# Convolution block: fewer dummy products, nine of sixteen shifted copies on ScalarE, high parts of odd tiles on VectorE

**Trace summary.** How to read it: one execution, slowest core, us unless ns; L and a number is a source line. 1 busy time by engine, 2 the same in 40 slices (tenths; PEclk the granted TensorE clock), 3 DMA queues, 4 the chain that set the end, 5 groups by cost and what they waited for, 6 DMA issues and landing times.

```text
span 1789.7 us, 33395 instructions
## 1 busy us (share of the span) xinstructions
PE 1725.6 (96%) x13720; PEld 1622.5 (91%) x13720; DVE 1222.5 (68%) x2002; ACT 899.9 (50%) x1532; POOL 160.1 (9%) x209
## 2 busy tenths in 40 slices
PE   6999999998999999999999999999999998999998
PEld 5879998897589998999988799999899996699998
DVE  7968786766877666766556468664677657777664
ACT  5556355434854454444455455444544545555452
POOL 5101410100010001000010030001200011020000
PEclk9999999998999999999999999999999998999999
DMA  5315656531045555555534225555455552145553
GB/s 175 107 62 176 235 183 204 168 129 48 2 153 189 185 192 200 177 171 179 191 120 142 95 95 177 177 177 189 142 178 186 189 202 83 52 153 188 187 196 123
DMA packets 76471, 276.37 MB, mean 154 GB/s; under 512 B 8672, under 2 KB 9824, under 8 KB 76192
## 3 DMA queue, kind: packets, MB, share of 16 engines
q1 hardware_dynamic: 75168, 270.57, 45.5%
q0 software_dynamic: 288, 2.30, 0.4%
q10 hardware_dynamic: 864, 1.38, 0.2%
HBM read 273.16 MB, written 1.05 MB: 153 GB/s over the span
## 4 chain that ended last, share of the span: by engine, by line
PE 83%; DVE 12%; ACT 2%; DMA 2%; issue 1%; ACTq 0%; DVEq 0%
PE acc L1927 43%; PE mix L1927 19%; PE acc L1923 5%; PE acc L1924 3%; DVE wl L2206 3%; DVE xl L2218 2%; DVE scr L415 1%; DMA arrived<-in_w 1%; DVE x L2244 1%; PE acc L1947 1%; DVE y L2238 1%; PE mix L2013 1%; DVE scr L409 1%; PE acc L1969 1%; PE mix L813 1%
## 5 line engine op out<-in xcount | busy, mean ns | idle before, releaser
L2206 DVE TENSOR_TENSOR wl<-arrived,wh 128x1024 fp32r<-128x1024 f32 x514 | 636.6, 1240 | 371.6 <-ACT wh L2066 359.7
L2066 ACT ACTIVATE wh<-arrived 128x1024 fp32r<-128x1024 f32 x514 | 541.3, 1059 | 571.1 <-DMA arrived<-in_w 570.3
L1927 PE MATMUL acc<-xh,wh 128*128 128x256 f32 (+1 forms) x1504 | 431.6, 287 | 0.2
L1927 PE MATMUL acc<-xh,wl 128*128 128x256 f32 (+1 forms) x1504 | 428.6, 285 | 0.0
L1927 PE MATMUL acc<-xl,wh 128*128 128x256 f32 (+1 forms) x1504 | 428.4, 285 | 0.0
L1927 PE MATMUL acc<-hx,wh 128*128 128x256 f32 (+1 forms) x1664 | 302.9, 283 | 0.0
L1927 PEld LDWEIGHTS acc<-xh,wh 128*128 128x128 f32 x1504 | 285.9, 190 | 5.1 <-issue 3.4
L1927 PEld LDWEIGHTS acc<-xh,wl 128*128 128x128 f32 x1504 | 286.3, 190 | 0.0
L1927 PEld LDWEIGHTS acc<-xl,wh 128*128 128x128 f32 x1504 | 285.1, 190 | 0.2
L1927 PE MATMUL mix<-xh,wh 128*128 128x256 f32 (+1 forms) x960 | 274.1, 286 | 0.9 <-DVE wl L2206 0.9
L1927 PE MATMUL mix<-xh,wl 128*128 128x256 f32 (+1 forms) x960 | 272.8, 284 | 0.0
(11 more groups left out here) (453 smaller groups left out, 2194.6 us busy)
## 6 DMA issues: line engine op xcount, KB each, us to landing
arrived<-in_w SPq DMA_DIRECT2D x514, 512.0 KB, 3.3
scr<-in_cmp_w POOLq DMA_DIRECT2D x1, 2048.0 KB, 8.9
x<-in_x ACTq DMA_DIRECT2D x4, 272.0 KB, 6.8
out<-x SPq DMA_DIRECT2D x8, 128.0 KB, 1.7
par<-in_par ACTq DMA_DIRECT2D x1, 235.0 KB, 7.2
scr<-in_positions POOLq DMA_DIRECT2D x1, 128.0 KB, 6.9
scr<-in_cmp_w POOLq DMA_DIRECT2D x1, 32.0 KB, 10.0
scr<-in_w_gate POOLq DMA_DIRECT2D x1, 32.0 KB, 2.1
```

Of the source, the lines that this page charges most:

```text
L1927: ins = nc.tensor.matmul(bank(name, t)[:, 0:L - c], w_part[:, h.slot, w], v_part[:, k, c:], start=(k == 0 and w_part is wh and v_part is h ...
L2066: nc.scalar.activation(wh[:, h.slot, :], raw(h.slot), ACT.Copy).then_inc(w_hi, 1)
L2206: nc.vector.tensor_tensor(wl[:, h.slot, :], raw(h.slot), wh[:, h.slot, :].bitcast(F32), ALU.subtract).then_inc(w_lo, 1)
```

**Starting point.**

| what | value |
|---|---|
| time, median of 3 runs | 1794.88 us (1792.03 to 1795.09) |
| time of the profiled execution | 1791.46 us |
| its span | 1789.7 us |
| mean granted clock of TensorE | 0.984 |
| busy: TensorE, VectorE, ScalarE, GpSimd | 96%, 68%, 50%, 9% |
| granted clock in the stretch 97 to 103 us | 0.72 |
| granted clock in the stretch 112 to 114 us | 0.50 |

**Reference program.**

```python
def conformer_conv_module(h, w_in, b_in, w_dw, b_dw, ln_g, ln_b, w_out):
    a, g = jnp.split(h @ w_in + b_in, 2, axis=-1)
    u = a * jax.nn.sigmoid(g)
    u = lax.conv_general_dilated(
        u, w_dw[:, None, :].astype(u.dtype), window_strides=(1,),
        padding=[(CONV_WIDTH - 1, 0)], dimension_numbers=('NWC', 'WIO', 'NWC'),
        feature_group_count=D_MODEL) + b_dw          # CONV_WIDTH = 31, D_MODEL = 1024
    uf = u.astype(jnp.float32)
    mu = jnp.mean(uf, axis=-1, keepdims=True)
    var = jnp.mean(jnp.square(uf - mu), axis=-1, keepdims=True)
    uf = (uf - mu) * lax.rsqrt(var + LN_EPS) * ln_g.astype(jnp.float32) + ln_b.astype(jnp.float32)
    u = jax.nn.silu(uf).astype(h.dtype)
    return u @ w_out
```

**Patch.** The number of dummy products drops from 10 to 2 ahead of the last product of the mean, from 10 to 4 ahead of the variance, from 3 to 1 ahead of the spread, and from 6 to 3 ahead of `conv_out`. ScalarE makes nine instead of six of the sixteen shifted copies in chunks 0 to 6, and six as before in the last. The high parts of the odd tiles of `hh` are made by VectorE instead of ScalarE, and VectorE's scaled, high and low parts are put in another order.

```diff
--- before.py
+++ after.py
@@ -269,8 +269,11 @@
         ctap = scr[:, _o + 2 * SHIFTS * (SEQ + REACH) + 32:_o + 2 * SHIFTS * (SEQ + REACH) + 288].rearrange("p (j i g) -> p j i g", j=KD, i=TAPS // SHIFTS)
         c_u, c_diag, c_pe = sem("c_u"), sem("c_diag"), sem("c_pe")
         c_xa, c_xd = sem("c_xa"), sem("c_xd")
-        ACT_COPIES = [(0, g) for g in range(SHIFTS)] + [(1, 0), (1, 1)]
-        DVE_COPIES = [(s, g) for s in range(SHIFTS) for g in range(SHIFTS) if (s, g) not in ACT_COPIES]
+        COPIES = [(s, g) for s in range(SHIFTS) for g in range(SHIFTS)]
+
+        def act_share(j):
+            return 9 if j < KD - 1 else 6
+
         c_g, c_s, c_v, c_mu, c_d, c_sq, c_var, c_root, c_z, c_w, c_pad = (
             sem(n) for n in ("c_g", "c_s", "c_v", "c_mu", "c_d", "c_sq", "c_var", "c_root", "c_z", "c_w", "c_pad"))
 
@@ -321,24 +324,24 @@
                     ins.then_inc(c_pe, 1)
                 if j >= 2:
                     if j == KD + 1:
-                        still(10)
+                        still(2)
                     pe.wait_ge(c_v, j - 1)
                     ins = nc.tensor.matmul(mix[0][:, 0:SEQ], ones[:], cv[:, j - 2, :], start=(j == 2), stop=(j == KD + 1))
             ins.then_inc(c_mu, 1)
-            still(10)
+            still(4)
             for j in range(KD):
                 pe.wait_ge(c_sq, j + 1)
                 for b in range(2):
                     s = META + P * b
                     ins = nc.tensor.matmul((stat, mix[1])[b][:, 0:1], sq[:, j, s:s + P], ones[:, 0:1], start=(j == 0), stop=(j == KD - 1))
             ins.then_inc(c_var, 1)
-            still(3)
+            still(1)
             pe.wait_ge(tok_rec, 1)
             for b in range(2):
                 s = SPREAD + META + P * b
                 ins = nc.tensor.matmul(stat[:, s:s + P], tok_inv[:, b:b + 1].to_broadcast([P, P]), ident[:], start=True, stop=True)
             ins.then_inc(tok_spread, 1)
-            still(6)
+            still(3)
             opening([("conv_out", t) for t in range(4)], hh, hl, META, (m_hi, 0), (m_lo, 0))
             gemm("conv_out", hh, hl, META, None, first=4)
 
@@ -348,7 +351,7 @@
                 act.wait_ge(c_u, j + 1)
                 if j >= 2:
                     act.wait_ge(c_pe, j - 1)
-                for s, g in ACT_COPIES:
+                for s, g in COPIES[:act_share(j)]:
                     ins = nc.scalar.activation(cx[32 * s:32 * s + 32, j % 2, g, :], cu[32 * g:32 * g + 32, j, s:s + SEQ + REACH], ACT.Copy)
                 ins.then_inc(c_xa, 1)
 
@@ -379,8 +382,11 @@
             for j in range(KD):
                 act.wait_ge(c_z, j + 1)
                 nc.scalar.activation(cv[:, j, :], cv[:, j, :], ACT.Silu, scale=col("ln_g", j), bias=col("ln_b", j)).then_inc(c_w, 1)
-                act.wait_ge(c_w, j + 1)
-                nc.scalar.activation(hh[:, j, META:], cv[:, j, :], ACT.Copy).then_inc(m_hi, 1)
+                if j % 2 == 0:
+                    act.wait_ge(c_w, j + 1)
+                    if j:
+                        act.wait_ge(m_hi, j)
+                    nc.scalar.activation(hh[:, j, META:], cv[:, j, :], ACT.Copy).then_inc(m_hi, 1)
             for m in range(KD):
                 residual(1, m, "conv_out")
 
@@ -411,7 +417,7 @@
                 dve.wait_ge(c_u, j + 1)
                 if j >= 2:
                     dve.wait_ge(c_pe, j - 1)
-                for s, g in DVE_COPIES:
+                for s, g in COPIES[act_share(j):]:
                     ins = nc.vector.tensor_copy(cx[32 * s:32 * s + 32, j % 2, g, :], cu[32 * g:32 * g + 32, j, s:s + SEQ + REACH])
                 ins.then_inc(c_xd, 1)
                 if j == 0:
@@ -431,12 +437,29 @@
             dve.wait_ge(c_root, 1)
             nc.vector.reciprocal(tok_inv[:, 0:2], tok_root[:, 0:2]).then_inc(tok_rec, 1)
             dve.wait_ge(tok_spread, 1)
-            for j in range(KD):
+
+            def scaled(j):
                 dve.wait_ge(c_sq, j + 1)
                 nc.vector.tensor_tensor(cv[:, j, :], cv[:, j, :], spread(META), ALU.mult).then_inc(c_z, 1)
-                if j:
-                    low(j - 1)
-            low(KD - 1)
+
+            def high(j):
+
+                dve.wait_ge(c_w, j + 1)
+                dve.wait_ge(m_hi, j)
+                nc.vector.tensor_copy(hh[:, j, META:], cv[:, j, :]).then_inc(m_hi, 1)
+
+            for j in range(4):
+                scaled(j)
+            for j in (4, 6):
+                high(j - 3)
+                scaled(j)
+                scaled(j + 1)
+            for j in (4, 6):
+                low(j - 4)
+                low(j - 3)
+                high(j + 1)
+            for j in range(4, KD):
+                low(j)
             for m in range(KD):
                 tail(1, m, "conv_out", BASE["conv_out"] + m)
```

**Estimate beforehand.** TensorE was taken as the engine without gaps in the convolution's loop, with everything behind it a chain. Savings of 5.0 us, 3.6 net after the loop's cost, less 0.4 for the clock, gave 1791.7 us, range 1788.5 to 1795.0.

**Outcome.** The kernel needs nearly the same time, 0.17% less.

| | before | changed |
|---|---|---|
| median, 22 runs each | 1794.99 us (1791.88 to 1801.72) | 1791.43 us (1787.87 to 1798.28) |
| ratio to before | | 0.9983, 95% interval 0.9976 to 0.9991 |
| the profiled execution, and its span | 1791.46, 1789.7 | 1796.74, 1795.0 |

The kernel became faster by 0.17%, about 3.1 us by the ratio and 3.6 by the medians. The profiled execution of the changed kernel lies 5.3 us above its own median and above the profiled one of before, so the two spans must not be subtracted. What can be compared are stretches of the two traces, each from a landmark of its own.

The account below looks back on a forecast made before the run.

Parts of the forecast that it names:

- First block: Ahead of the mean's last product: two dummies instead of ten, all on the chain, give 1.78 us.
- Second block: Ahead of the variance: four dummies instead of ten give about 1.2 us, as the first square is only then there.
- Third block: Ahead of the spread: one dummy instead of three gives 0.75 us, the reciprocal being done about 0.8 before three end.
- The allowance for the clock: On the total: 0.4 us taken off the gain for a clock that fewer dummies hold up less well.
- High parts: ScalarE's Silu and high copies, 7.68 us: with four copies moved, 6.3 to 6.4, giving 1.3 us.
- Loop: Convolution's loop: ScalarE's nine copies reach TensorE 0.25 us later and its weight split slides; about 1.4 us more.
- the five chunks in the middle: In the convolution's loop: 0.25 us later per chunk from ScalarE's nine copies, 1.2 us over five chunks.
- the last chunk: End of the convolution's loop: VectorE, which subtracts ScalarE's slid weight split, arrives about 0.8 us later.
- the faster start: Start of the convolution's loop: gives back about 0.6 us.
- The strongest way to slower: Opening of conv_out: TensorE at half clock, 48 products, about 5.7 us more, near 1797; chance of slower 0.07.

**Why the prediction's total was right and several of its terms were not.**

**The main cause.** The kernel became faster because fewer dummy products lie on the serial chain between the last chunk and `conv_out`. With only the dummies reduced, the kernel took 1791.33 us, a ratio of 0.9982 (0.9969 to 0.9995); with the whole change 1791.43 us and 0.9983 (0.9976 to 0.9991). The copies alone gave 1.0012 (1.0000 to 1.0023), the high parts alone 1.0002 (0.9989 to 1.0015). The surest part is the first block, cut from ten to two: the last product of the mean starts 2.77 us behind the one before it in all three traces with ten dummies and 0.97 or 0.98 in all four with two, so 1.8 us of the 3.1 that the whole change gained. How the rest divides up isn't shown.

**First block, right.** The forecast was 1.78 us; 1.80 was found.

**Second block, nearly right in its stretch, not shown in the total.** The forecast was 1.2 us, as TensorE would then wait for the first square. The first product of the variance came 1.03 us nearer to the last of the mean (2.66 to 1.63), and with no dummies at all TensorE waits 1.03 us there for that square. But with this block alone put back to ten the kernel took 1790.21 us, ratio 0.9973 (0.9958 to 0.9988), not more than with four. In its trace the sixteen products of the variance ran at full level and gave back 1.4 us. So whether cutting this block pays stays open.

**Third block, size off, and the products ahead of it went the other way.** The forecast was 0.75 us less between variance and spread, as three dummies at half clock outlasted the reciprocal by 0.8. From the end of the variance to the spread, three traces with three dummies take 1.42 us and four with one take 0.84 or 0.85, so the block gave 0.57. But the variance itself took 4.90 us instead of 3.65: the clock fell 2.2 us after its first product instead of 3.3, so more of the one-column products took 0.43 us instead of 0.22. From the variance's first product to the spread it was 5.74 us with the change and 5.07 before.

**The allowance for the clock, too small in the traces, open in the timed runs.** The forecast took 0.4 us off. The stretch 107 to 124 us had 3.4 us at half level in the trace of before and 10.2 in that of the change. The variance alone paid 1.25 us for it, and the high parts lost their gain to it. But the trace of before was a lucky one: two other kernels with its dummies had 6.8 us, and their variance took 4.23 and 4.11 us. Over eight traces it was 3.4, 6.8 or 10.2, with each of the first two values on kernels with ten dummies and on kernels with fewer. The two longest came with the dummies reduced. Leaving all of them out gave 6.8, and another 3.4 us more than in the other traces just ahead of that stretch. In the timed runs the reduced dummies alone gained 3.2 us, where the forecast had 3.7 for the three blocks, but the interval is 0.9 to 5.6. Whether the change itself lengthens the half level stays open; single traces don't tell. The Trainium skill, TensorE: Matmul & The Clock Gate, section What's actually happening, says that the number of slow matmuls at a start varies from run to run in one and the same kernel. The traces agree in kind: around chunk 0, where four kernels have the same code and a gap of 2.6 to 2.7 us, the clock stayed full in two executions and fell to 0.50 in two.

**High parts, mechanism right only while ScalarE paces the stretch.** The forecast was 1.3 us, with ScalarE pacing the opening of `conv_out`. With all high parts on ScalarE it does: from the first Silu to the first low-part product three traces took 10.40 to 10.45 us, with 3.4, 6.8 and 10.2 us at half level. With four of them on VectorE, Silu and high parts finished sooner, in 6.15 us instead of 7.68, but then TensorE became the slower one. Its 64 products followed each other without a gap, and at half level they are 0.21 us apart instead of 0.12. The same distance took 9.37 and 9.55 us in two traces where the half level ended early in the opening, 9.73 in a third, where six dummies at half level held the first product up until 1.7 us after the first Silu instead of 1.1, and 10.19 and 10.49 where the half level lasted 3.3 and 3.9 us into the opening; the last is the changed kernel's. So the part is worth 0 to 1.1 us, by how long the half level lasts, and 1.0002 (0.9989 to 1.0015) alone can't tell it from nothing.

**Loop, mechanism right, size open.** The forecast said that ScalarE's nine copies end last, that a chunk takes 0.25 us more, that VectorE reaches the last chunk late by a slid weight split, and that the loop costs 1.4 us. The trace shows each: GpSimd's products 10.11 us apart instead of 9.88, VectorE idle 1.72 us for ScalarE's rounding, and the loop 76.46 us instead of 75.09, 1.37 more. Of the terms, the five chunks in the middle cost 1.1 us (forecast 1.2), the last chunk 0.6 (0.8), and the faster start gave back 0.4 (0.6). What the forecast left out is that the 75.09 isn't what six copies always give. With ten copies on VectorE TensorE stands still for 2.6 to 2.7 us ahead of the first chunk's depthwise products, and in two of four traces the clock fell there, which made the loop 76.54 and 76.68 us. With seven copies the gap was 1.5 to 1.7 us, and in none of four traces did the clock fall. The mean of the loops is 75.87 us with six copies on ScalarE and 76.49 with nine, a cost of 0.6 us, but two traces of four are no frequency. The timed runs say 2.1 us (0 to 4.1) for the copies alone, and 0.9 for the whole change against the same kernel with the copies put back (1790.48 us, ratio 0.9978), with overlapping intervals. So a cost is likely, and 1.4 is not contradicted.

**The sum.** Forecast were 1791.7 us, 3.2 below before, and 1791.43 came, 3.1 below by the ratio. That it came so near is luck in part. The two kept traces by themselves show only 0.8 us: the loop 1.37 longer, the end 2.18 shorter (27.79 to 25.61). The first block gave what was forecast; against the forecast, the second gave 0.2 less in its stretch, the third 0.2 less, the high parts 1.3 less, and the slower variance took 1.25 where 0.4 had been set aside for all of the clock. The timed runs, over many executions, gave about 2.3 us more than this pair of traces, and which stretch that comes from isn't shown; of the eight traces, that of before had the shortest loop and, with one other, the shortest half level. The strongest way to slower, half level through the whole opening, happened for more than a third of it in the changed kernel's trace (115.88 to about 119.7 of 9.39 us) and took the gain of that opening, not more: before the change ScalarE had made the opening as long as that. The forecast had put it at 48 products and 5.7 us; the opening has 64, of which the change's trace ran 17 at half level.

**Why no span can be read alone.** From the first product of the next norm's sum to the end of the span, code that none of these kernels changes, the eight traces took 1638.4 to 1647.0 us. The changed kernel's was the longest (1795.0 less 147.99), which is why its profiled execution looks slower than that of before (1789.7 less 148.15, 1641.5) while its median is lower.

**What to carry to other kernels.**

Products issued only to keep TensorE busy take their full time where the next instruction is ready before they end (here 1.8 us for the eight that were cut from the first block); count them as work on the chain. Whether they give it back through the clock has to be timed for each gap: six more in the second gap here took 1.0 us and the kernel was no slower (1790.21 us against 1791.43). When work moves from a fast engine to a slower one in a loop, compare the moment at which each ends, not the sum of busy time: here VectorE was relieved of 0.94 us per chunk and the loop got longer, 76.46 us instead of 75.09. When an engine is relieved, ask which one paces the stretch next and at which clock: here TensorE did, and at half level it took the gain. Where a change is worth 0.1 to 0.3% and the clock moves between executions, cut the traces into stretches from a landmark, take several traces of each kernel, and leave the total to many timed runs.

**What the runs showed of the hardware that was not expected.**

- TensorE's half-level stretches behind the loop lasted 3.4, 6.8 or 10.2 us in the eight traces, and in two traces, with the second block of ten back and with no dummies, the variance's sixteen one-column products ran at full level throughout (mean granted clock 1.00 from 109 to 113 us in the former), while the clock fell on their way in the other six. With no dummies an earlier half-level stretch, around the last chunk's depthwise products, lasted 6.8 us (granted clock 0.50 from 99 to 105 us); in the other seven traces it lasted 3.4.
- In the first chunk, a gap of TensorE of 2.6 to 2.7 us was followed by full clock in two executions and by half in two; one of 1.5 to 1.7 us by full clock in all four.
- VectorE's `cu` product took 0.48 us when GpSimd's `cdiag` product was not running (chunk 7) and 1.97 when it started 0.24 us behind that of GpSimd (chunk 6, 83.44 against 83.20); it ended 0.29 us after GpSimd's product. In the kernel with only the dummies reduced, ten copies that met such a product took 4.75 us instead of 3.13. The Trainium skill, SBUF — State Buffer, section Who interferes with whom, says that a VectorE instruction with two inputs in SBUF contends with a GpSimd instruction that reads SBUF, as the ports they share are an exclusive lock, and that issue order decides who blocks; the 1.97 us and the end just behind GpSimd's agree.
